# Attention in another order: pool input by rows, its means as products with bands, both softmaxes under other tiles, results rounded from the banks

**Profiler page.** One profiled execution on the slowest core, in us unless ns is written; L12 is line 12 of the kernel. 1 busy time (PEld: TensorE's weight loads), 2 busy tenths in 40 slices (PEclk: granted clock), 3 DMA queues, 4 the chain that ended last, 5 costly groups with the idle time before them and its releaser, 6 DMA issues.

```text
span 1400.4 us, 24199 instructions
## 1 busy us (share of the span) xinstructions
PE 1342.2 (96%) x8988; PEld 1208.2 (86%) x8988; DVE 1003.1 (72%) x2013; ACT 833.3 (60%) x1862; POOL 234.2 (17%) x209
## 2 busy tenths in 40 slices
PE   5999989999989898999999999999999999999996
PEld 5676778999989797999989999999988888888885
DVE  5855867787777666399987878788866666666666
ACT  4544556774435544544458898988955555555553
POOL 1001110000000010289983222222100000000000
PEclk9999999999999989999999999999999999999998
DMA  7321236888967324545554444444455555555553
GB/s 244 130 97 61 70 133 203 279 285 274 332 216 291 109 79 138 166 164 172 178 178 136 139 148 150 143 146 151 145 187 167 192 184 191 186 192 182 193 183 119
DMA packets 68454, 242.78 MB, mean 173 GB/s; under 512 B 7717, under 2 KB 7984, under 8 KB 67888
## 3 DMA queue, kind: packets, MB, share of 16 engines
q1 hardware_dynamic: 67104, 235.44, 50.5%
q0 software_dynamic: 944, 5.49, 1.2%
q10 hardware_dynamic: 288, 0.30, 0.1%
HBM read 240.14 MB, written 1.05 MB: 172 GB/s over the span
## 4 chain that ended last, share of the span: by engine, by line
PE 88%; DVE 7%; ACT 2%; issue 1%; DMA 1%; POOL 0%; ACTq 0%; DVEq 0%
PE bank L397 26%; PE bank L398 25%; PE bank L399 25%; PE bank L876 4%; DVE w_lo L1332 2%; PE bank L511 1%; PE bank L491 1%; DMA ring<-in_tiles 1%; PE bank L691 1%; DVE rstd L1341 1%; ACT w_hi L947 1%; DMA cols<-in_cols 1%; PE bank L864 1%; PE bank L476 1%; PE bank L734 1%
## 5 line engine op out<-in xcount | busy, mean ns | idle before, releaser
L1332 DVE TENSOR_TENSOR w_lo<-ring,w_hi 128x512 fp32r<-128x512 f32 x696 | 486.2, 738 | 182.9 <-ACT w_hi L947 169.6
L397 PE MATMUL bank<-h_hi,w_hi 128*128 128x256 f32 x1792 | 525.2, 293 | 32.4 <-DVE w_lo L1332 15.2
L398 PE MATMUL bank<-h_lo,w_hi 128*128 128x256 f32 x1792 | 510.1, 285 | 0.0
L399 PE MATMUL bank<-h_hi,w_lo 128*128 128x256 f32 x1792 | 509.6, 284 | 0.0
L947 ACT CAST w_hi<-ring 128x512 fp32r<-128x512 f32 x792 | 451.1, 616 | 56.4 <-PE bank L399 28.1
L397 PEld LDWEIGHTS bank<-h_hi,w_hi 128*128 128x128 f32 x1792 | 346.0, 193 | 45.4 <-issue 18.1
L398 PEld LDWEIGHTS bank<-h_lo,w_hi 128*128 128x128 f32 x1792 | 347.2, 194 | 1.4 <-issue 1.2
L399 PEld LDWEIGHTS bank<-h_hi,w_lo 128*128 128x128 f32 x1792 | 346.5, 193 | 0.0
L397 PE MATMUL bank<-w_hi,g_hi 128*128 128x512 f32 x512 | 203.1, 397 | 0.6 <-DVE w_lo L1332 0.4
L399 PE MATMUL bank<-w_hi,g_lo 128*128 128x512 f32 x512 | 202.5, 395 | 0.0
L398 PE MATMUL bank<-w_lo,g_hi 128*128 128x512 f32 x512 | 202.5, 395 | 0.0
(11 more groups left out here) (320 smaller groups left out, 1486.9 us busy)
## 6 DMA issues: line engine op xcount, KB each, us to landing
ring<-in_tiles SPq DMA_DIRECT2D x140, 512.0 KB, 3.8
ring<-in_experts_u SPq DMA_DIRECT2D x128, 512.0 KB, 3.4
ring<-in_experts_v SPq DMA_DIRECT2D x128, 512.0 KB, 3.5
ada_w<-in_w_ada SPq DMA_DIRECT2D x64, 384.0 KB, 5.1
att<-in_att POOLq DMA_DIRECT2D x1, 2048.0 KB, 9.5
const<-in_const POOLq DMA_DIRECT2D x1, 1280.0 KB, 6.1
xT<-in_x SPq DMA_DIRECT2D x1, 1024.0 KB, 5.7
const<-in_const POOLq DMA_DIRECT2D x2, 512.0 KB, 6.2
```

The source lines that it names most:

```text
L397: mm(out, weight[0], moving[0], start=start, stop=False, skip_group_check=skip)
L398: mm(out, weight[0], moving[1], start=False, stop=False, skip_group_check=skip)
L399: return mm(out, weight[1], moving[0], start=False, stop=stop, skip_group_check=skip)
L1332: tt(w_lo[:, j % 2, half(n)], ring[:, j % RING, half(n)], w_hi[:, j % 2, half(n)], ALU.subtract).then_inc(rest_by_vector, 1)
```

**Timings so far.**

| what | value |
|---|---|
| time, median of 3 runs | 1406.23 us |
| the profiled execution: its own time | 1401.69 us |
| the profiled execution: its span | 1400.4 us |
| busy share of TensorE products (PE) | 96% |
| busy share of VectorE (DVE) | 72% |
| busy share of ScalarE (ACT) | 60% |
| share of PE in the chain of work that ended last | 88% |
| mean granted TensorE clock | 0.984 |
| last product of `qk` to first of `out2` | 449.4 to 504.5 us |

**Reference program.**

```python
mod = silu(c) @ w_ada + b_ada
sh1, sc1, g1, sh2, sc2, g2 = split(mod)
h = rmsnorm(x, norm1_g) * (1.0 + sc1) + sh1
q, k, v, u = split(h @ w_in, [A, 2 * A, 3 * A])          # A = 512
attn = dilated_attention(q, k, v)                        # 8 heads of 64
# pool: for each of 4 groups of 128 channels, window w in (2, 4, 8, 16)
mixed = (upper - lower) / cnt - uf[:, :, sl]             # mean of the last w tokens, less the token
outs.append(einsum('bsc,ce->bse', mixed, w_pool[g]))
pool = concatenate(outs) * pool_scale
x = x + g1 * (concatenate([attn, pool]) @ w_out)
h2 = rmsnorm(x, norm2_g) * (1.0 + sc2) + sh2             # then the experts
```

**Change tried.**

- `pool_in` is laid out by rows, so that its product has tokens on the partitions and four tiles fill two banks; it now comes first, and the scores of the first 128 tokens stand behind its first tile, those of the second 128 tokens behind its second.
- The two softmaxes run in the other order (first 128 tokens first), beside `pool_in` and the start of `value2`.
- The means of the pool less the token are products of the rows with constant bands (`window_sums`, 12 products of plain floats of 128 columns), in place of 10 sums of shifted rows, 4 products with the counts and 4 subtractions on VectorE. They stand between tiles of `value2`, as do the product with the pool weights and the transposes of the first probabilities.
- One of four `mod_sums` stays between the tiles of `value2`; the other three go behind the tiles 1, 2 and 3 of `out2`.
- The pool and attention results are rounded straight from the banks; the copy `mixT2` is gone. The first tile of `out2` takes its pool half first and its attention half second.
- The four products for the modulation that VectorE did beside `pool_in` are done beside `value2`. Two of the four copies of the second transposed probabilities go from ScalarE to VectorE.

```diff
+        base = STREAM["pool_in"]
+        value_tile(base, 0, 2)
+        nc.tensor.wait_ge(qk_copied, DC)
+        scores(0)
+        value_tile(base + 1, 1, 2)
+        scores(1)
+        value_tile(base + 2, 2, 2)
+        value_tile(base + 3, 3, 2)
+        base = STREAM["value2"]
+        nc.tensor.wait_ge(att_biased, 2)
+        value_tile(base, 0, 4)
+        nc.tensor.wait_ge(up_copied, TT)
+        nc.tensor.wait_ge(att_biased, 6)
+        window_sums()
+        value_tile(base + 1, 1, 4)
         nc.tensor.wait_ge(att_divided, 1)
+        transpose_probs(0, (2, 3))
+        nc.tensor.wait_ge(mixed_ready, 2)
+        nc.tensor.wait_ge(poolw_loaded, 16)
+        pool()
+        value_tile(base + 2, 2, 4)
+        mod_sums(6, 0, 2)
+        value_tile(base + 3, 3, 4)
+        nc.tensor.wait_ge(att_divided, 2)
+        nc.tensor.wait_ge(probs_copied, 2)
+        nc.tensor.wait_ge(mod_ready, 3)
+        transpose_probs(1, (2, 3, 6, 7))
         nc.tensor.wait_ge(values2_ready, 2)
-        nc.tensor.wait_ge(att_biased, 4)
-        transpose_probs(1, (0, 1, 4, 5))
-        nc.tensor.wait_ge(ada_added, 2 * DC * RING)
-        nc.tensor.wait_ge(att_biased, 6)
-        mod_sums(2, 0, 2)
-        mod_sums(2, DC, 3)
+        attend(0)
         nc.tensor.wait_ge(probs_copied, 4)
+        nc.tensor.wait_ge(probs_copied_by_vector, 2)
         attend(1)
-        nc.tensor.wait_ge(att_divided, 2)
-        transpose_probs(0, (3, 4))
-        mod_sums(5, 0, 4)
-        mod_sums(5, DC, 5)
-        nc.tensor.wait_ge(probs_copied, 6)
-        attend(0)
...
+        def window_sums():
+            for g in range(HC):
+                out = in_pair(0, g)
+                mm(out[:, 0:P], up_rows[:, 0, chunk(g)], bands[:, g, 0:P], start=True, stop=True)
+                mm(out[:, P:T], up_rows[:, 0, chunk(g)], bands[:, g, P:T], start=True, stop=False)
+                step = mm(out[:, P:T], up_rows[:, 1, chunk(g)], bands[:, g, T:BAND], start=False, stop=True)
+                if g % 2:
+                    step.then_inc(windows_summed, 1)
...
         base = STREAM["out2"]
-        for n in range(DC):
+        for part, ready in ((1, HC), (0, HC + 2)):
+            nc.tensor.wait_ge(*rest_at(base, part))
+            nc.tensor.wait_ge(out2_h_rest, ready)
+            for c in range(part * DC // 2, (part + 1) * DC // 2):
+                step = add_parts(banks[0][:, 0:T], tile_parts(base, c), h_parts(c), ...)
+        step.then_inc(tile_used, 2)
+        for n in range(1, DC):
+            if n >= RING:
+                nc.tensor.wait_ge(out2_added, n - RING + 1)
+            product3(banks[n % RING][:, 0:T], base + n, h_parts)
+            if n == 1:
+                nc.tensor.wait_ge(ada_added, 2 * DC * RING)
             if n < RING:
-                nc.tensor.wait_ge(pool_scaled, n + 1)
-            else:
-                nc.tensor.wait_ge(out2_added, n - RING + 1)
-            product3(banks[n % RING][:, 0:T], base + n, h_parts, inputs=(out2_h_rest, 2, 4) if n == 0 else None)
+                mod_sums(6, (n - 1) * DC, n + 2)
```

More of the change, by code:

```diff
@@ L25 @@
 WINDOWS = (2, 4, 8, 16)
-PAD = 16
 PEER_HEADS, NKEYS, TOPK = 8, 128, 16
@@ L93 @@
 N_CONST1 = _at
-COUNT_AT = A_HEADS * P + A_HEADS * T
-ATT_COLS = COUNT_AT + HC * T
+BAND = T + P
+BANDS_AT = A_HEADS * P + A_HEADS * T
+ATT_COLS = BANDS_AT + HC * BAND
 FIRST_U = N_TILES
@@ L107 @@
 GROUP_AFTER = [U_BEFORE_HOT + 6 * g // 5 for g in range(N_GROUPS)]
-ADA_AFTER = [n for n in range(32) if n % 4 != 3] + [n for n in range(32, 76) if not 36 <= n < 40]
+ADA_AFTER = [n for n in range(32) if n % 4 != 3] + [n for n in range(32, 80) if not 36 <= n < 40 and not 72 <= n < 76]
 def ada_after(n):
@@ L200, in build @@
         v2_sb = sb("v2_sb", [TT, HALF], three)
-        up = sb("up", [HC, PAD + T], three)
-        sums = [sb(f"sums{b}", [PAD + T], three) for b in range(2)]
+        up_rows = sb("up_rows", [TT, HALF], three)
         mixed = sb("mixed", [HC, T], three)
-        mixT2 = sb("mixT2", [DC, T], three)
         scratch3 = sb("scratch3", [DC, T], three)
@@ L261, in build @@
     final_sums, final_root = acts[:, 3 * DC, 0:2 * TT], acts[:, 3 * DC, 8:8 + TT]
+    bands = att[:, BANDS_AT:ATT_COLS].rearrange("p (g n) -> p g n", g=HC)
     def acts_view(at, a, b):
@@ L338, in build @@
     ada_normed, att_h_rounded, att_h_rest = sem("ada_normed"), sem("att_h_rounded"), sem("att_h_rest")
-    qk_copied, up_copied, up_padded, values2_ready = (sem(n) for n in ("qk_copied", "up_copied", "up_padded", "values2_ready"))
+    qk_copied, up_copied, values2_ready = (sem(n) for n in ("qk_copied", "up_copied", "values2_ready"))
     att_scored, att_biased, att_peak, att_exp, att_divided = (sem("att_" + n) for n in ("scored", "biased", "peak", "exp", "divided"))
-    probs_turned, probs_copied, attended, mixed_ready = (sem(n) for n in ("probs_turned", "probs_copied", "attended", "mixed_ready"))
-    pooled, pool_scaled, att_copied = sem("pooled"), sem("pool_scaled"), sem("att_copied")
+    probs_turned, probs_copied, probs_copied_by_vector, attended = (
+        sem(n) for n in ("probs_turned", "probs_copied", "probs_copied_by_vector", "attended"))
+    windows_summed, mixed_ready, pooled = sem("windows_summed"), sem("mixed_ready"), sem("pooled")
     out2_h_rounded, out2_h_rest, out2_added, out2_squared = (sem("out2_" + n) for n in ("h_rounded", "h_rest", "added", "squared"))
@@ L763, in tensor_program, with scores @@
             product3(banks[n % 2][:, 0:T], base + n, h_parts)
[L764 to L770, removed]
+        score_banks = ((4, 5), (0, 1, 6, 7))
+        def scores(t):
             S = (t + 1) * P
             per_bank = 512 // S
-            for n_bank in range(A_HEADS // per_bank):
-                b = first_bank + n_bank
+            for n_bank, b in enumerate(score_banks[t]):
                 for n in range(per_bank):
@@ L780, in scores, with in_pair, pool @@
                 step.then_inc(att_scored, 1)
[L782 to L790, removed]
+        def in_pair(b, g):
+            return banks[b + g // 2][:, g % 2 * T:(g % 2 + 1) * T]
+        def window_sums():
[6 more added lines that the diff above has]
+                    step.then_inc(windows_summed, 1)
+        def pool():
+            for g in range(HC):
+                step = mm(in_pair(0, g), poolw[:, g, :], mixed[:, g, :], start=True, stop=True)
+                if g % 2:
+                    step.then_inc(pooled, 1)
         def transpose_probs(t, room):
@@ L798, in transpose_probs @@
                     step.then_inc(probs_turned, 1)
-        out_banks = (6, 7)
         def attend(t):
[L803 to L809, removed]
@@ L811, in tensor_program @@
-        nc.tensor.wait_ge(att_divided, 1)
-        nc.tensor.wait_ge(values2_ready, 2)
-        nc.tensor.wait_ge(att_biased, 4)
-        transpose_probs(1, (0, 1, 4, 5))
-        nc.tensor.wait_ge(ada_added, 2 * DC * RING)
-        nc.tensor.wait_ge(att_biased, 6)
-        mod_sums(2, 0, 2)
-        mod_sums(2, DC, 3)
+            for pair in range(2):
+                for n, h in enumerate(HEAD_ORDER):
+                    if h // 4 == pair:
+                        lo = A_DIM * (h % 2)
+                        bank, at = banks[4 + pair], (h // 2 % 2) * T + t * P
+                        for k in range(t + 1):
+                            step = mm(bank[lo:lo + A_DIM, at:at + P], v2_sb[:, k, h * A_DIM:(h + 1) * A_DIM], pT[t][:, k, n, :],
+                                      start=k == 0, stop=k == t)
+                step.then_inc(attended, 1)
@@ new lines, in tensor_program @@
+        base = STREAM["pool_in"]
+        nc.tensor.wait_ge(x_copied, 2 * DC - 1)
+        value_tile(base, 0, 2)
[11 more added lines that the diff above has]
+        window_sums()
@@ L833, in tensor_program @@
-        base = STREAM["out2"]
-        for n in range(DC):
+        base = STREAM["out2"]
+        for part, ready in ((1, HC), (0, HC + 2)):
+            nc.tensor.wait_ge(*rest_at(base, part))
+            nc.tensor.wait_ge(out2_h_rest, ready)
+            for c in range(part * DC // 2, (part + 1) * DC // 2):
+                step = add_parts(banks[0][:, 0:T], tile_parts(base, c), h_parts(c), part == 1 and c == DC // 2, part == 0 and c == DC // 2 - 1)
+        step.then_inc(tile_used, 2)
[5 more added lines that the diff above has]
+                nc.tensor.wait_ge(ada_added, 2 * DC * RING)
@@ L882, in tensor_program @@
         nc.tensor.wait_ge(keys_loaded, 16)
-        nc.tensor.wait_ge(att_copied, 2)
         nc.tensor.wait_ge(norm_root, 5)
@@ L1190, in scalar_program @@
                 copy_x(n + 2)
[L1191 to L1195, removed]
         def exponentials(t):
-            nc.scalar.wait_ge(att_peak, 2 - t)
+            nc.scalar.wait_ge(att_peak, t + 1)
             for h in range(A_HEADS):
@@ L1201, in exponentials, with copy_probs @@
                     accum_out=stats[t][:, 1, h:h + 1]).then_inc(att_exp, 1)
[L1203 to L1208, removed]
+        def copy_probs(t, b, i):
```

(100 more changed lines are left out.)

**Estimate beforehand.** TensorE was taken to set the end from the last qk product to the first of out2. Removed 9.6 us less 3.6 added, plus up to 1 from clock: about 7 us saved, 1399.2 us, range 1395.5 to 1403.0.

**After the run.** Run time went down by 0.72%.

The changed kernel takes 1396.53 us, the median of 4 executions (1394.41 to 1397.37), against 1406.25 us before in the same comparison: a ratio of 0.9928, 95% interval 0.9914 to 0.9942. That is 9.7 us saved by the medians, where about 7 us were forecast; the time lies inside the forecast range.

The account below looks back on a forecast made before the run.

Parts of the forecast that it names:

- pool input: Product of the pool input, now laid out by rows: claimed to cost the same within half a microsecond.
- Waits, 6.5 us net removed: TensorE between last qk product and out2: 7.0 us of waits go, at most some 0.5 us remain.
- Slow spells, 3.1 us, and up to 1 us elsewhere: Dense products behind two waits lost 1.6 and 1.5 us to low clock; higher clock elsewhere saves up to 1 us.
- The modulation sums only move, and give nothing: TensorE's modulation sums, 7.4 us, only move; three quarters go between out2 tiles, where no waits could hide them.
- Window sums, 3.6 us: The 12 new plain-float products, 24 records, add about 3.6 us on TensorE, priced from 32 records taking 4.76 us.
- The means on VectorE were off the path: VectorE work replaced by window sums ended before TensorE asked for it, so its removal gives nothing.
- The rival, thin products strewn between dense tiles pull the clock down again and again: Between dense tiles: five slow spells at 1.5 us and a missed 2 us wait, about 1409.5 us; slower 0.04.

**Why the prediction was right, and where it was off.**

The direction and the place were right: TensorE set the end between the last `qk` product and `out2`, and what could be won was its waits and its slow spells. The main cause of the 9.7 us is shown by the stage around the attention, which went from 80.4 to 68.4 us: TensorE's time without work in it fell from 6.3 to 0.2 us, and its granted clock rose from 0.92 to 1.00, so that it does not run at half clock (1.2 for 2.4 GHz) anywhere in the stage. Before, TensorE worked through 13.7 us of the stage at half clock, so I estimate that the clock gave half of that, 6.8 us. Two runs put a part of each back into the changed kernel: with all modulation sums in one row, and no new wait, it took 1400.18 us, and with one wait of 2.83 us put in, 1400.42 us, against 1396.53.

The terms add up: waits 6.1, clock 6.8, pool input 0.6 (its 12 products of 512 columns by rows come every 0.227 us where 24 of 256 came every 0.12 us), attention products some 1.1, less 2.6 for the new window sums, make 12.0 us, what the stage lost; the terms of the clock and of the attention are estimates. The attention products got faster at full clock too: 16 records of the old order took 1.51 us, in a trace of the kernel before with two tiles rounded ahead of one softmax, and 48 of the new take 3.41 us. The change takes the heads in another order there, but no run tried that alone.

Point by point:

- *Waits, 6.5 us net removed*: right in kind, 6.1 measured. 7.0 us were priced and 0.5 us left over for new waits; none came, but the wait ahead of `out2`, put at 2.7 us, is 1.87 in the trace.
- *Slow spells, 3.1 us, and up to 1 us elsewhere*: too small, and the largest error. Only the dense tiles behind two waits had been priced, and they account for 3.4 us. Two further spells of half clock lay in the row of thin products, over attention products for the most part and the pool product (487.9 to 491.3 and 498.1 to 501.6 us), and were worth 3.4 us more.
- *The modulation sums only move, and give nothing*: this step failed. With all four sums put back into one row in the changed kernel, TensorE still without waits, the clock was 0.51 for 13 us and the stage took 74.8 us, 6.4 us more; the time was 3.7 us longer by the medians, 1400.18 us. Where the sums stand decides how fast they and the products behind them run. In the old order the step held: with half of the sums moved alone, the kernel before took 1406.37 us for 1406.71 us. There new waits came where the sums had been, and the row still ran some 6.9 us at half clock.
- *Window sums, 3.6 us*: measured 2.6 us. The price was taken from attention products that were themselves at half clock for most of their row (0.50 up to 491.3 us).
- *The means on VectorE were off the path*: consistent with the trace of before, where the last of them ended at 497.8 us and TensorE used them from 499.7 us; no run tested it alone.
- *The rival, thin products strewn between dense tiles pull the clock down again and again*: the opposite was true. Strewn, they left the clock at 1.00; in one row they pulled it to 0.51.
- *Given back*: about 1.8 us, which the forecast did not have. At the handover to the experts TensorE waits 2.8 us in both kernels, and in the trace of the changed kernel a spell at 0.58 follows, in the two traces of before none.

That the forecast came within 3 us is in part luck: the clock, the window sums, the pool input and the attention products gave some 5 us more than was priced, and what was given back and the smaller waits took some 2 us of that away.

A wait by itself: one of 2.83 us between dense tiles, put into the changed kernel, cost 4.6 us of the stage, 1.8 of them through a slow spell behind it; one of 1.49 us ahead of `out2` cost only itself in the trace and nothing that the time shows (1396.47 us). With two tiles rounded ahead of one softmax, alone, the kernel before took 1404.34 us: its waits stayed at about 6 us in all, in other places, and its clock rose from 0.92 to 0.96. So of the two parts that were tried alone in the old order one brings about a quarter of the saving in the time, and the other nothing that can be measured. The new order as a whole, with dense tiles over both softmaxes and between the thin products, brings the rest; which of its untried parts are needed, no run shows.

What stays open is why the same wait is followed by a slow spell in some traces and not in others. The wait of 1.87 us ahead of `out2` has one behind it in both traces of the kernel before, and none where the rounding or half of the sums was moved. At the handover to the experts the clock from 724 to 740 us is 0.89 in the changed kernel and in all three of its variants, 1.00 in both traces of the kernel before and with half of its sums moved, and 0.79 with its rounding moved. So the 1.8 us given back more likely belong to the change than to one execution, but no run isolates them.

Nor does any trace show the usual execution of the kernel before: its two traces have spans of 1400.4 and 1402.8 us at a clock of 0.984 and 0.983, while 26 timed executions of it have a median span of 1405.4 us, most of them at 0.980 or 0.981. The clock of the changed kernel's executions is 0.984 to 0.987. That agrees with a saving by the clock, but where those executions lose their further 2 to 5 us is not shown, and the agreement of 10.2 us from one trace of each with the timed ratio may be in part chance.

**What to carry to other kernels.**

Price a chain of small products on TensorE together with its granted clock: here the clock was worth as much as the waits (6.8 and 6.1 us). Put thin products (one-column sums, transposes, small plain-float products) between dense tiles, and put dense tiles over the work of the other engines; a long row of thin products can run slow even when TensorE never waits, and a single wait that is mended may only move on. Before a row of the trace is used as a price, look whether it ran at half clock.

**What the runs showed of the hardware.**

- TensorE busy without a gap does not keep its clock: in the changed kernel with all modulation sums in one row, the clock stood at 0.51 from 487 to 500 us, in one-column sums and the transposes behind them, with TensorE busy 13.00 of 13.00 us. The Trainium skill ("TensorE: Matmul & The Clock Gate", Part 1) says that the gate has two levels, 1.2 and 2.4 GHz, and goes by how busy the engine has been recently; the two levels agree with the traces (stretches at 1.00 and 0.50), and the traces add that the clock fell here while TensorE's records left no gap.
- A wait of 2.83 us between dense tiles was followed by 4 us at 0.57, one of 1.49 us was followed by 1.00, and the wait of 2.8 us at the experts' handover by 1.00 in the kernel before and 0.58 in the changed one. The length of the wait alone does not decide: one of 1.87 us ahead of `out2` was followed by 0.50 in the kernel before and by 1.00 in it with half of the modulation sums moved.
- The same code in the same kernel has slow spells in one execution and none in another: 0.83 or 1.00 from 54 to 64 us and from 164 to 174 us in the two traces of the kernel before. The two profiled spans differ by 2.4 us (1400.4 and 1402.8) while the stage of interest agrees to 0.1 us.
